# Modulation units spread over the later key tiles, norm rows from broadcast columns, and eight value units whole in fp32

## The diff under test

- Of the 32 ada units, 5, 7 and 12 follow the key units `kb`+1, +2 and +3 in `RAW`, where 16 followed `kb`+1 and 8 followed `kb`+3; the other 8 stay among `cx`. The calls on VectorE, ScalarE and TensorE are placed anew for it.
- The eight `v` units of the first two heads are all in `NATIVE` (two of them were). `head_roots` waits for GpSimd's last `z_lo`.
- The two gain rows were made by GpSimd (four `diag` products of 128x1024) and eight fp32r matmuls ahead of the tail of `ro`. Each is now made by eight fp32 matmuls whose stationary operand is a gain column broadcast over 128, with the identity as the moving one: `gain_y` at the same place, `gain_f` after `wo` in place of `keep_clock(6)`. Its copy on ScalarE moves behind `pair_hi(3)`.

```diff
--- before.py
+++ after.py
@@ -78,7 +78,7 @@
 
 
 ADA_AFTER = {}
-for _n, _count in ((1, 16), (3, 8)):
+for _n, _count in ((1, 5), (2, 7), (3, 12)):
     ADA_AFTER[U["kb"] + _n] = _count
 for _n in range(4):
     ADA_AFTER[U["cx"] + 2 * _n + 1] = 2
@@ -104,7 +104,7 @@
 
 
 NATIVE = {U[name] + i for name, count in STAGES if name in ("q", "cx", "v", "up") for i in range(count)
-          if name in ("q", "cx") or i % 4 == 3}
+          if name in ("q", "cx") or name == "v" and i < 8 or i % 4 == 3}
 _split_before = [sum(1 for t in range(s) if t not in NATIVE) for s in range(N_SPLIT)]
 FFN_RING = tuple(range(SLOTS, FFN_SLOTS)) + tuple((_split_before[U["up"]] + n) % SLOTS for n in range(SLOTS))
 SLOT, BEFORE, AHEAD, _holder = [], [], [], {n: U["wo"] - 1 for n in range(SLOTS, FFN_SLOTS)}
@@ -264,10 +264,7 @@
     scale_h = sb("scale_h", [P, KT], after())
     gain_y = sb("gain_y", [P, KT], after())
     gain_f = sb("gain_f", [P, KT], after())
-    GAIN = after()
-    gain_hi = sb("gain_hi", [P, 2, KT], after(), F32R)
-    gain_lo = sb("gain_lo", [P, 2, KT], after(), F32R)
-    mask_row = sb("mask_row", [P, HALO], GAIN)
+    mask_row = sb("mask_row", [P, HALO], after())
     dec = sb("dec", [P, 8, 8], after())
     eps = sb("eps", [P, 1], after())
     ssq = sb("ssq", [P, NALL], after())
@@ -348,8 +345,8 @@
     og_hi = sb("og_hi", [P, 16, P], AT, F32R)
     og_lo = sb("og_lo", [P, 16, P], AT + 8 * kb, F32R)
     x1 = sb("x1", [P, D], AT + 16 * kb)
-    diag_hi = [sb(f"diag_hi{n}", [P, KT, P], KR + 4 * kb * n, F32R) for n in range(2)]
-    diag_lo = [sb(f"diag_lo{n}", [P, KT, P], KR + 4 * kb * (2 + n), F32R) for n in range(2)]
+
+
 
     m_n = sb("m_n", [P, D], HX + 16 * kb)
     m_hi = sb("m_hi", [P, KT, P], HX + 20 * kb, F32R)
@@ -401,7 +398,7 @@
     as_add, rs_mm, rs_ev, a_hi_ok, a_lo_ok = sems("as_add rs_mm rs_ev a_hi_ok a_lo_ok")
     zc_ev, z_sh, z_mm, z_ev, z_hi_ok, z_lo_ok, z_lo_ok_p = sems("zc_ev z_sh z_mm z_ev z_hi_ok z_lo_ok z_lo_ok_p")
     ones_ok = sem("ones_ok")
-    gain_ok, dg_ok, row_mm, row_ok = sems("gain_ok dg_ok row_mm row_ok")
+    gain_ok, row_mm, row_ok = sems("gain_ok row_mm row_ok")
     o_sq, o_rt, o_inv, og_ok, og_t, og_hi_ok, og_lo_ok = sems("o_sq o_rt o_inv og_ok og_t og_hi_ok og_lo_ok")
     mg_mul, mg_ok, mg_t, m_hi_ok, m_lo_ok = sems("mg_mul mg_ok mg_t m_hi_ok m_lo_ok")
     y_act, y_dve, y_t, h2_act, h2_dve, h2_hi_ok, h2_lo_ok = sems(
@@ -522,14 +519,6 @@
                 pool.wait_ge(z_hi_ok, d + 1)
                 pool.tensor_tensor(z_lo[:, d, :], z_sum[:, d, :], z_hi[:, d, :].bitcast(F32), ALU.subtract).then_inc(z_lo_ok_p, 1)
 
-            pool.wait_ge(gain_ok, 6)
-            pool.wait_ge(w_done, U["xn"] + NALL)
-            pool.wait_ge(z_sh, 2 * KT)
-            for n in range(2):
-                for part, out in ((gain_hi, diag_hi[n]), (gain_lo, diag_lo[n])):
-                    pool.tensor_tensor(out[:, :, :], ident[:, :].unsqueeze(1).broadcast_to([P, KT, P]),
-                                       part[:, n, :].bitcast(F32).unsqueeze(2).broadcast_to([P, KT, P]), ALU.mult).then_inc(dg_ok, 1)
-
             def act_low(b):
                 pool.wait_ge(up_a, 2 * b + 2)
                 pool.tensor_tensor(act_lo[:, 2 * b:2 * b + 2, :], a_raw[b % 2][:, :, :],
@@ -738,8 +727,8 @@
                 transposed_out(("q", b))
             keys_out(16)
             for j in range(17, len(JOBS)):
-                if j in (21, 24):
-                    hi_through(U["kb"] + 2 + j // 24)
+                if j in (19, 22):
+                    hi_through(U["kb"] + 2 + j // 22)
                 keys_out(j)
 
             for b in range(2):
@@ -814,6 +803,7 @@
 
 
             def head_roots(blk):
+                act.wait_ge(z_lo_ok_p, KT - 1)
                 for h in (2 * blk, 2 * blk + 1):
                     need(act, o_sq, h)
                     act.activation(junk2[:, 0:DV], ps[:, h, :], ACT.Square, accum_out=onum[:, 0, h:h + 1]).then_inc(o_sq, 1)
@@ -838,9 +828,8 @@
                 if i == 3:
                     heads_hi(1)
                 if i == 16 - TAIL:
-                    for n in range(2):
-                        act.wait_ge(row_mm, n + 1)
-                        act.activation(gain_row[n][:, :], pair(3 - n), ACT.Copy).then_inc(row_ok, 1)
+                    act.wait_ge(row_mm, 1)
+                    act.activation(gain_row[0][:, :], pair(3), ACT.Copy).then_inc(row_ok, 1)
 
             for n in range(2):
                 hi_through(U["wo"] + 1 + 2 * n)
@@ -887,6 +876,8 @@
                     pair_hi(0)
             for n in range(1, 4):
                 pair_hi(n)
+            act.wait_ge(row_mm, 2)
+            act.activation(gain_row[1][:, :], pair(1), ACT.Copy).then_inc(row_ok, 1)
 
 
             def ffn_conv(b):
@@ -1221,21 +1212,22 @@
             rotate(1, 1)
             lo_through(U["kb"] + 2)
             decay_scores(1)
+            raw_through(RAW_OF[U["kb"] + 2] + 3)
             key_modulation(0)
             rotate(2, 0)
             rotate(2, 1)
             lo_through(U["kb"] + 3)
-            raw_through(RAW_OF[U["kb"] + 3] + 3)
+            raw_through(RAW_OF[U["kb"] + 3] + 5)
             decay_scores(2)
             key_modulation(1)
-            raw_through(RAW_OF[U["kb"] + 3] + 7)
+            raw_through(RAW_OF[U["kb"] + 3] + 10)
             job_done(dve, JOB_OF[7, "X"])
             dve.tensor_tensor(h_own[:, :, :], hz_hi[:, :, 0:P + HALO].bitcast(F32), hz_lo[:, :, 0:P + HALO].bitcast(F32), ALU.add).then_inc(own_ok, 1)
             dve.wait_ge(own_ok, 2)
             dve.wait_ge(mask_ok, 2)
             dve.tensor_tensor(h_own[:, :, P:P + HALO], h_own[:, :, P:P + HALO],
                               mask_row[:, :].unsqueeze(1).broadcast_to([P, KT, HALO]), ALU.mult).then_inc(halo_own, 1)
-            raw_through(RAW_OF[U["kb"] + 3] + 8)
+            raw_through(RAW_OF[U["kb"] + 3] + 12)
             for b in range(2):
                 for i in range(8):
                     n = 8 * b + i
@@ -1286,11 +1278,6 @@
                     dve.scalar_tensor_tensor(scale_h[:, :], mod_b[:, 16:24], 1.0, vec[:, V_GFFN:V_GFFN + KT], ALU.add, ALU.mult).then_inc(mod_ok, 1)
                     dve.tensor_tensor(gain_y[:, :], mod_b[:, 0:8], vec[:, V_GPOST:V_GPOST + KT], ALU.mult).then_inc(gain_ok, 1)
                     dve.tensor_tensor(gain_f[:, :], mod_b[:, 24:32], vec[:, V_GFPOST:V_GFPOST + KT], ALU.mult).then_inc(gain_ok, 1)
-                    for n, g in enumerate((gain_y, gain_f)):
-                        dve.wait_ge(gain_ok, 2 + 2 * n)
-                        dve.tensor_scalar(gain_hi[:, n, :], g[:, :], 1.0, None, ALU.mult).then_inc(gain_ok, 1)
-                        dve.wait_ge(gain_ok, 3 + 2 * n)
-                        dve.tensor_tensor(gain_lo[:, n, :], g[:, :], gain_hi[:, n, :].bitcast(F32), ALU.subtract).then_inc(gain_ok, 1)
                 if i == 14:
                     scores_lo(0)
             scores_lo(1)
@@ -1367,7 +1354,7 @@
                                   m_hi[:, tiles, :].rearrange("p k t -> p (k t)").bitcast(F32), ALU.subtract).then_inc(m_lo_ok, 1)
             for i in range(8 - TAIL):
                 lo_through(min(AHEAD[U["wo"] + i], U["up"] + LOOK - 2))
-            dve.wait_ge(row_ok, 2)
+            dve.wait_ge(row_ok, 1)
 
             def mean_bias(first, bias, done):
                 dve.tensor_scalar(num(bias), num(first), 1.0 / D, EPS, ALU.mult, ALU.add).then_inc(done, 1)
@@ -1610,8 +1597,9 @@
             for j in range(18, 22):
                 keys(j)
             scores(1)
+            keys(22)
             key_modulation(0)
-            for j in range(22, 26):
+            for j in range(23, 26):
                 keys(j)
             scores(2)
             key_modulation(1)
@@ -1716,7 +1704,7 @@
                         h = 2 * blk + r
                         if s in NATIVE:
                             done = pe.matmul(ps[:, h, :], z_sum[:, k, h * P:(h + 1) * P], raw[HOME[n]][:, r * HALF:(r + 1) * HALF],
-                                             start=False, stop=(k == KT - 1))
+                                             start=(k == 0), stop=(k == KT - 1))
                             continue
                         x = (z_hi[:, k, h * P:(h + 1) * P], z_lo[:, k, h * P:(h + 1) * P])
                         done = product(ps[:, h, :], x, weights(s, slice(r * HALF, (r + 1) * HALF)), k == 0, k == KT - 1)
@@ -1745,7 +1733,7 @@
 
             def merged_transposes(n):
                 pe.wait_ge(mg_ok, n + 1)
-                pe.wait_ge(row_ok, 2)
+                pe.wait_ge(row_ok, 1)
                 for j in range(4):
                     done = transpose(ps[:, 4 + n, j * P:(j + 1) * P], m_n[:, (4 * n + j) * P:(4 * n + j + 1) * P])
                 done.then_inc(mg_t, 1)
@@ -1758,13 +1746,15 @@
                 if k == 3:
                     head_transposes(1)
             pe.wait_ge(og_lo_ok, HEADS)
-            for n in range(2):
-                pe.wait_ge(dg_ok, 2 * n + 2)
```

(15 more changed lines are left out.)

## The program it belongs to

```python
mod = silu(c) @ w_ada + b_ada                      # w_ada: 1024 x 6144
h = rms_norm(x, g_pre) * (1 + mod[1]) + mod[0]     # the same for the context
p = h @ w_in                                       # q, k, v, gates, convolution inputs
scores = (q @ k.T) * decay * dk ** -0.5            # 4 heads, dk 256, dv 512
y_ret = (silu(g) * rms_norm(scores @ v)) @ w_ret_out
merged = sigmoid(ga) * y_conv + sigmoid(gb) * y_ret
x = x + mod[2] * rms_norm(merged @ w_o, g_post)
h = rms_norm(x, g_ffn) * (1 + mod[4]) + mod[3]
x = x + mod[5] * rms_norm(conv_ffn(h), g_fpost)
```

## Baseline

| | before |
|---|---|
| time, median of 3 runs | 577.0 us (575.39 to 577.51) |
| the profiled execution's own time | 576.51 us |
| its span (slowest core; the others 568.9 and up) | 574.5 us |
| TensorE busy | 527.8 us (92%) |
| VectorE busy | 415.6 us (72%) |
| ScalarE busy | 307.8 us (54%) |
| GpSimd busy | 94.8 us (17%) |
| HBM read | 135.89 MB, 237 GB/s over the span |
| mean granted TensorE clock, by core | 0.976 to 0.980 |

### One profiled run, no edit

How to read it: one execution, slowest core, us unless ns; L and a number is a source line. 1 busy time by engine, 2 the same in 40 slices (tenths; PEclk the granted TensorE clock), 3 DMA queues, 4 the chain that set the end, 5 groups by cost and what they waited for, 6 DMA issues and landing times.

```text
span 574.5 us, 7285 instructions; the slowest of 8 cores (568.9 to 574.5 us)
## 1 busy us (share of the span) xinstructions
PE 527.8 (92%) x2598; PEld 416.9 (73%) x2598; DVE 415.6 (72%) x553; ACT 307.8 (54%) x465; POOL 94.8 (17%) x85
## 2 busy tenths in 40 slices
PE   3989999999949999899999899999898989999985
PEld 0179888668848999898877678886587767777664
DVE  1178945586856477268979737749997888999994
ACT  4187628712011010067877854327577688877772
POOL 1000000000000008600000000009500003666630
PEclk9999999999968999899999999999999989999999
DMA  8997631394890456999999998335999959999900
GB/s 248 304 298 255 184 110 74 94 318 144 291 289 3 163 166 209 327 335 340 313 334 341 315 337 294 113 110 144 276 285 340 341 171 305 339 333 332 314 7 37
DMA packets 37843, 136.89 MB, mean 238 GB/s; under 512 B 4208, under 2 KB 4592, under 8 KB 37680
## 3 DMA queue, kind: packets, MB, share of 16 engines
q1 hardware_dynamic: 37440, 134.59, 72.5%
q0 software_dynamic: 368, 1.84, 0.9%
HBM read 135.89 MB, written 0.52 MB: 237 GB/s over the span
## 4 chain that ended last, share of the span: by engine, by line
PE 53%; DVE 24%; DMA 14%; ACT 4%; issue 4%; DVEq 0%; SPq 0%; ACTq 0%
DVE w_lo L985 13%; PE ps L1458 12%; PE ps L1460 12%; PE ps L1459 12%; PE ps L1637 6%; DMA raw<-w_ada_a 4%; DMA late<-w_gb 4%; DMA late<-w_g 3%; PE ps L1556 3%; PE ps L1478 2%; DVE ada_acc L973 2%; PE ps L1493 2%; DVE u_y L1429 2%; ACT w_hi L570 2%; DVE u_y L1431 2%
## 5 line engine op out<-in xcount | busy, mean ns | idle before, releaser
L985 DVE TENSOR_TENSOR w_lo<-late,w_hi 128x1024 fp32r<-128x1024 f32 x92 | 124.0, 1376 | 35.3 <-ACT w_hi L570 35.0
L570 ACT ACTIVATE w_hi<-late 128x1024 fp32r<-128x1024 f32 x92 | 96.1, 1057 | 61.7 <-DMA late<-w_cb 30.5
L985 DVE TENSOR_TENSOR w_lo<-raw,w_hi 128x1024 fp32r<-128x1024 f32 x55 | 73.0, 1341 | 13.2 <-ACT w_hi L570 13.0
L570 ACT ACTIVATE w_hi<-raw 128x1024 fp32r<-128x1024 f32 x55 | 57.9, 1058 | 38.4 <-DMA raw<-w_k 27.7
L973 DVE SCALAR_TENSOR_TENSOR ada_acc<-raw,silu_c,ada_acc 128x1024 f32<-128x1024 f32 x28 | 36.0, 1286 | 6.2 <-DVE ada_acc L973 5.1
L523 POOL TENSOR_TENSOR z_lo<-z_sum,z_hi 128x512 fp32r<-128x512 f32 x7 | 11.8, 1721 | 146.4 <-ACT z_hi L810 146.3
L1458 PE MATMUL ps<-w_hi,hz_hi 128*128 128x512 f32 x80 | 32.3, 404 | 3.3 <-DVE w_lo L985 3.2
L1458 PE MATMUL ps<-hx_hi,w_hi 128*128 128x256 f32 (+1 forms) x96 | 33.1, 345 | 1.2 <-DVE hx_lo L1005 1.2
L1458 PE MATMUL ps<-a_hi,w_hi 128*128 128x512 f32 x80 | 31.7, 396 | 1.0 <-ACT z_sum L807 0.9
L1458 PE MATMUL ps<-w_hi,h_hi 128*128 128x512 f32 x66 | 30.5, 463 | 1.2 <-DVE h_lo L1404 1.2
L1459 PE MATMUL ps<-a_lo,w_hi 128*128 128x512 f32 x80 | 31.6, 395 | 0.0
(11 more groups left out here) (269 smaller groups left out, 1293.3 us busy)
## 6 DMA issues: line engine op xcount, KB each, us to landing
raw<-w_ada_b SPq DMA_DIRECT2D x32, 512.0 KB, 6.2
late<-w_up SPq DMA_DIRECT2D x26, 512.0 KB, 9.2
raw<-w_up SPq DMA_DIRECT2D x18, 512.0 KB, 9.3
raw<-w_ada_a SPq DMA_DIRECT2D x16, 512.0 KB, 11.2
late<-w_dn SPq DMA_DIRECT2D x16, 512.0 KB, 10.2
tok<-tokens SPq DMA_DIRECT2D x10, 512.0 KB, 11.0
late<-w_g SPq DMA_DIRECT2D x10, 512.0 KB, 19.7
late<-w_v SPq DMA_DIRECT2D x10, 512.0 KB, 19.2
```

The costliest lines, as they stand in the source:

```text
L570: act.activation(w_hi[SLOT[s]][:, :], raw[HOME[r]][:, :], ACT.Copy).then_inc(hi_done, 1)
L985: dve.tensor_tensor(lo[:, :], src[:, :], hi[:, :].bitcast(F32), ALU.subtract).then_inc(raw_used, 1)
```

## Timing with the edit

Run time went down by 1.0%.

The changed kernel takes 570.83 us (median of 4 runs, 569.9 to 573.99), the kernel before in the same comparison 577.25 us (4 runs). The ratio is 0.9898 with a 95% interval of 0.9857 to 0.9939: 6.4 us or 1.0% faster. The profiled execution took 569.9 us, its slowest core has a span of 568.1 us, and the mean granted clock by core, 0.976 to 0.980 before, is 0.982 to 0.991. In some executions the cores of one die or of both show a lower granted clock and take some per cent longer; unless a clock is given beside a time, it is from an execution without this.

The account below looks back on a forecast made before the run. It took TensorE's waiting for VectorE in the late keys and VectorE's splitting in the values to bind. From 577.0 us, -3.5 (late keys), -2 (values) and 0 (rows) gave 571.5 us, range 567.5 to 575.5.

Parts of the forecast that it names:

- The long wait goes: Late keys: with 5 ada units ahead, kb+2 is split before TensorE asks for head 1's scores; net -3.5 us at cx's start.
- some 4 us of new ones: Late keys: the 11 moved ada units delay block 0's column, kb+3's split and head 2's scores, some 4 us of waits.
- a little clock is regained: Late keys: a little of TensorE's clock, sagged to 0.88, comes back; counted within the net -3.5 us.
- The loads behind it: After the late keys: loads released by TensorE's progress should follow the earlier start of cx; no size given.
- Values: Values stage: six subtractions and GpSimd's diag products go; TensorE pays about 2.1 us more but loses idle time; net -2 us.
- 0.35 us a unit: Values stage: extra TensorE time of a whole unit over a split one, about 2.1 us for six.
- Rows: Gain rows: fp32 matmuls cost about the same, one row falls after wo, ScalarE's copy may cost some tenths: 0.
- The strongest way to the other side: Late keys and values: ada units before kb+3 starve TensorE all 7.4 us, whole units cost 2.1 us, gaps stay: 579.1 us.

## Afterwards

### Why the prediction was right, and where it was wrong

The forecast was 571.5 us (567.5 to 575.5); the kernel took 570.83 us. Direction and size hold. The wait that was to go did go, and VectorE was relieved in the values, but the clock was put at almost nothing, and a saving in the values was counted to a part of the change that wasn't needed for it. That the sum fits better than its terms is luck: the two gains came out 2.7 us larger than forecast (5.6 + 2.6 instead of 3.5 + 2 us), and 1.85 us that were put at 0 were lost elsewhere.

The main cause of the measured outcome is the new order of the modulation units. In the kernel before TensorE stood still for 8.1 us in one wait for the scores of head 1, while VectorE added up 16 modulation units and then waited for a key unit to land. With the order of the modulation units alone changed, the late keys (from the first scores to the first output of `cx`) took 80.55 us instead of 85.80 us; in the changed kernel they took 80.20 us, 5.6 us less. This gain has two halves: TensorE stood still for 4.91 us instead of 7.96 us in the stretch, 3.0 us less, and the same 458 matmuls kept it busy for 75.22 us instead of 77.91 us, 2.7 us less, because the clock behind the long wait had been low. For 12 us behind it the mean granted clock was 0.61 (median of eight cores), a mixture of the two levels, 1.2 and 2.4 GHz; in the changed kernel it was 0.90. That the pause itself lowers the clock is shown by 35 spare matmuls put into the wait and nothing else: the wait stayed as long, the clock behind it 1.00, and the late keys took 81.20 us against 85.80 us on the same chip. So the clock cost 4.6 us in the kernel before. The second cause, worth 2.6 us, is that VectorE no longer holds up the values.

- "The long wait goes and some 4 us of new ones come, a little clock is regained: net -3.5 us." The wait shrank from 8.1 to 0.7 us. New waits came at the places named: 1.8 us for the column of block 0, 2.4 us for a split unit. TensorE's idle time in the stretch fell by 3.0 us, where 7.4 minus 4, 3.4 us, had been forecast: this part was right. One reading under it was not: VectorE did not wait 8.31 us for the key unit. It added up modulation units until 162.8 us and then stood still for 2.0 us; the 8.31 us are the transfer of the key unit, which had 16 modulation units ahead of it in the stream:

```profile
161.53 1.28 DVE L973 SCALAR_TENSOR_TENSOR ada_acc<-raw,silu_c,ada_acc 128x1024 f32<-128x1024 f32 x1 [0.21 <-DVE ada_acc L973]
164.81 1.22 DVE L985 TENSOR_TENSOR w_lo<-raw,w_hi 128x1024 fp32r<-128x1024 f32 x1 [2.00 <-ACT w_hi L570]
```

  The term that was mis-sized is the clock: "a little" (0.1 us in the sum) was 2.7 us. The window of the wait, which the forecast looked at, has a clock of 0.88; the window behind it, from 168 to 180 us on the same core, has 0.64. A pause is priced by its length and by the slow matmuls that follow. The Trainium skill says of this, in "TensorE: Matmul & The Clock Gate", section "What's actually happening", that "the default state is throttled, and activity releases the throttle"; the traces agree: spare matmuls kept 1.00, an idle wait of the same length led to 0.58.

- "The loads behind it are released by TensorE's progress and follow." They did, but for 0.7 us in the rest of `cx` (waits for `w_cx` went from 3.4 to 4.4 us on one core) and 0.35 us up to the scores' row sums. With the order of the modulation units alone changed, 4.45 of the 5.25 us were still there at the last output of `up`.

- "Values: six more whole units remove six subtractions; they cost TensorE 2.1 us and save 4.2: net -2 us." Measured -2.6 us (34.10 to 31.50 us), and the whole units alone give -2.65 us. But the gain rows alone, which take four `diag` products off GpSimd, give more: 30.80 us, -3.3 us, with the units still split. Either change takes VectorE off the path; once it is off, the other brings nothing. On top of the rows the whole units cost 31.50 - 30.80 = 0.7 us (two chips, on both of which the kernel before took 34.10): a whole unit takes TensorE 1.72 us where a split one takes 1.4, so that it is busy for all 31.5 us of the stretch, against 30.0 us busy and 0.8 us of waits with the rows alone. The price of that, 0.35 us a unit in the forecast, does not follow from the 1.88 us used there, which gives 0.48; measured it is 0.32. The step that failed is taking both reliefs of VectorE as one term: the six removed subtractions and the `diag` products, beside which a subtraction took 2.91 us, are each enough. The Trainium skill's "SBUF — State Buffer", section "Who interferes with whom", states that VectorE and GpSimd contend for one shared pair of ports and that it is an exclusive lock. The timeline agrees: subtractions of 2.91 us and `diag` products of 2.88 us end in turns, and a subtraction takes 1.21 us once the products are gone.

- "Rows: 0 us, at most some tenths for the copy." Alone they are worth -3.3 us in the values and +0.9 us at the start of `up`; on top of the whole units, 0 and +0.8 us. The step that failed is the 0 for both: the relief in the values was counted to the whole units alone, and the copy, though named, was under-priced. It takes 1.0 us of ScalarE, and 0.77 us of it stand on the chain of waits of the changed kernel, between the split of the normed tiles and the next weight unit:

```profile
454.90 0.77 ACT gain_row L880
455.67 0.13 issue
455.80 1.06 ACT w_hi L559
456.87 0.02 issue
456.89 1.24 DVE w_lo L976
```

With the rows alone and the copy moved behind the first output of `up`, the start of `up` took 15.85 us instead of 16.8 us on the same chip, and 15.75 us with the old rows. The second row's matmuls in the pause behind `wo` cost nothing that can be seen, as forecast.

- The strongest way to the other side (579.1 us: the units in front of kb+3 starve TensorE for the 7.4 us again, and the whole units cost their 2.1 us) did not come. The starving in front of kb+3 was one wait of 2.4 us.

### What to carry to other kernels

Look at the granted clock in the window behind a long wait, not only in the wait: here 8 us of standing still cost 4.6 us more, and three waits of 4.9 us together, none over 2.4 us, still cost some 2 us more (an estimate: 75.2 us of TensorE for matmuls that took 73.2 us at a clock of 1.00). With the modulation units alone moved, one of eight cores had the clock at 0.50 for 9 us behind such waits and took 86.1 us for the stretch, as long as before the change. Spare matmuls in the wait got 4.6 of the 5.6 us of this stretch without moving anything; on a chip whose cores were all held at a clock of 0.89 to 0.90 the same filling gained 0.2%, at most 0.4%. When two parts of a change relieve the same engine, run each alone before adding them up: here each was worth 2.65 to 3.3 us and both together 2.6, so that the whole units, a gain of 2.65 us by themselves, became a loss of 0.7 us on top of the rows. A GpSimd step that "costs nothing" off the path may still be paid for by VectorE; read VectorE's mean in the very stretch where GpSimd is busy.

### What the runs showed of the hardware

- An fp32 subtraction of 128x1024 on VectorE took 1.21 us alone, 2.31 us beside a GpSimd subtraction of 128x512 (which itself took 2.27 us instead of 1.3) and 2.91 us beside a GpSimd product of 128x1024 (2.88 us, and 1.89 us where VectorE was idle enough, in the kernel with the whole units alone).
- The chips of these runs are not alike. One held all eight cores at a mean clock of 0.87 to 0.90, and the kernel before took 605.21 us there against 577 us; the stages bound by TensorE grew (first to last `u_n` of `up` from 65.0 to about 71 us), the values stage of the kernel with the old rows, bound by VectorE, stayed at 34.10 us.
